# Norm weight spread by a matmul, bias tables read backwards, new rows loaded apart, probabilities turned ahead of the scores

### Which function is being tuned?

```python
h = rms_norm(x, ln1)                       # x * rsqrt(mean(x*x) + eps) * ln1
# attention: 3 groups (window, dilation) = (128,1), (512,4), (2048,16), 4 heads each
jd = i + nk - c                            # stream steps back from query i to key c, nk = 128
b_full = bias[:, jd]                       # relative-position bias, one row per head
s = einsum(q, k) * E**-0.5 + b_full        # masked where jd is not in 0..nk-1
p = exp(s - max(s)); den = sum(p); o = (p @ v) / den; lse = max + log(den)
# the three groups are weighted by softmax(lse) and summed
# sample: key and value lists = cached rows by stride, with the new token's row added at the end
```

### What was edited?

The first norm's weight was loaded by one DMA into all 128 partitions; now two rows of 512 elements are loaded into one partition each, TensorE multiplies them by a row of ones and ScalarE copies the two banks out. The bias vector was written 128 times to a DRAM scratch so that each partition could read it at its own offset; now the vector is built in the reverse order, each partition reads it straight from the small vector, and VectorE reads the table with a negative step. The sample's cached rows are loaded without the oldest one, so that the new token's row is loaded without waiting for them. In each step of the attention loop TensorE and VectorE turn and copy the probabilities before the scores instead of after. Four of the retention weights are loaded once the last head's group weights have arrived (step 84 of GpSimd's loop) instead of after the last scores (step 78).

```diff
+    ones = view("ones", OB, 128, F32, 1)
+    grow = view("grow", OB + 512, 512, F32, 1)
+    grow2 = view("grow2", OSC + 4096, 512, F32, 1)
...
     # TensorE
+        pe.wait_ge(*at("ones"))
+        pe.wait_ge(*at("gr"))
+        for i in range(2):
+            b = gbank(("gt", i), ("gt", i))
+            T.matmul(bank(b), lhsT=ones, rhs=(grow, grow2)[i], start=True, stop=True).then_inc(*pe_gemm("gtp", i))
...
         for s in range(NIT):
-            if s + 2 < NU:
-                pe_scores(s + 2)
             h, x_ = value_step(s)
             if h is not None and x_ < 16:
                 pe_turn(h, x_)
+            if s + 2 < NU:
+                pe_scores(s + 2)
...
     # ScalarE, ahead of the first squares
+        for i in range(2):
+            act.wait_ge(*at("gtp", i))
+            A.copy(out=gt1[:, 512 * i:512 * (i + 1)], in_=bank(bank_of["gt", i])).then_inc(*act_ev("gt", i))
...
     # VectorE
-                                         in1=bias[g][:, 256 - nk:256].unsqueeze(1).broadcast_to([128, k, nk]), op0=ALU.mult, op1=ALU.add)
+                                         in1=bias[g][:, 0:nk][:, ::-1].unsqueeze(1).broadcast_to([128, k, nk]), op0=ALU.mult, op1=ALU.add)
...
         for s in range(NIT):
-            if s + 2 < NU:
-                dve_scores(s + 2)
             h, x_ = value_step(s)
             if h is not None and x_ < 16:
                 dve_turned(h, x_)
+            if s + 2 < NU:
+                dve_scores(s + 2)
...
     # GpSimd
-            if s == 78:
-                pool.wait_ge(*at("sco", 79))
+            if s == 84:
+                pool.wait_ge(*at("wsi", 3))
                 for j in range(2, 6):
                     load_ret(j)
...
     # SyncE
-        sp.wait_ge(*at("tsk"))
-        src = tskew[4 * g + h, 127:127 + 128 * 382].rearrange("(c n) -> c n", n=382)[:, 0:256]
+        sp.wait_ge(*at("tvo"))
+        src = bass.AP(tensor=tvec.tensor, offset=383 * (4 * g + h), ap=[[1, 128], [1, 256]])
         Y.dma_start(out=bias[g], in_=src).then_inc(*bias_in[g]("bias", g, h, by=16))
...
-        Y.dma_start(out=smk[n % 2].rearrange("p (b e) -> p b e", b=4),
-                    in_=ck[g][:, 0:WINS[g]:DILS[g], hs].rearrange("b m e -> m b e")).then_inc(*smk_in[n % 2]("krest", n, by=16))
-
-    def sp_new_row(n):
-        h, g = n // 3, n % 3
-        sp.wait_ge(*at("krest", n))
+        Y.dma_start(out=smk[n % 2][1:128, :].rearrange("p (b e) -> p b e", b=4),
+                    in_=ck[g][:, DILS[g]:WINS[g]:DILS[g], hs].rearrange("b m e -> m b e")).then_inc(*smk_in[n % 2]("krest", n, by=16))
         sp.wait_ge(*(at("kvo", "smK", 2) if g == 2 else at("kvo", "smA", h)))
...
         for g in range(3):
-            Y.dma_start(out=bufs[g], in_=cv[g][b, 0:WINS[g]:DILS[g], :]).then_inc(*land[g]("vrest", g, b, by=16))
-        for g in range(3):
-            sp.wait_ge(*at("vrest", g, b))
+            Y.dma_start(out=bufs[g][1:128, :], in_=cv[g][b, DILS[g]:WINS[g]:DILS[g], :]).then_inc(*land[g]("vrest", g, b, by=16))
             sp.wait_ge(*at("kvo", "smV", g))
             Y.dma_start(out=bufs[g][0:1, :], in_=vs[g][b, WINS[g] - 1:WINS[g], :]).then_inc(*land[g]("vrow", g, b, by=16))
...
         Y.dma_start(out=cf, in_=cf_d[:, :]).then_inc(*c_cf("cf", by=16))
+        Y.dma_start(out=grow, in_=ln1g[0:1, 0:512]).then_inc(*c_gt("gr", by=16))
+        Y.dma_start(out=grow2, in_=ln1g[0:1, 512:1024]).then_inc(*c_gt("gr", by=16))
         load_x(0)
         Y.dma_start(out=identb, in_=cb_d[:, :]).then_inc(*c_cb("cb", by=16))
-        Y.dma_start(out=gt1, in_=ln1g[0:1, :].broadcast_to([128, D])).then_inc(*c_gt("gt", by=16))
...
-            if t == 14:
-                sp.wait_ge(*at("tvo"))
-                Y.dma_start(out=tskew.rearrange("u (c n) -> u c n", n=383),
-                            in_=tvec[:, :].unsqueeze(1).broadcast_to([12, 128, 383])).then_inc(*c_ts("tsk", by=16))
...
     # constants
-            ohg[bk[j], 383 * g + 255 - j] = 1.0
-            ohg[32, 383 * g + 255 - j] = 0.0
+            ohg[bk[j], 383 * g + 127 + j] = 1.0
+            ohg[32, 383 * g + 127 + j] = 0.0
```

More of the change, by code:

```diff
@@ L144, in build_once @@
     tvec = dscr("tvec", [12, 383])
-    tskew = dscr("tskew", [12, 128 * 383])
     lscr = dscr("lscr", [4, 64, 128])
@@ L207, in build_once @@
     attT = view("attT", OA, 4 * NT, BF16).rearrange("p (k n) -> p k n", k=4)
-    c_cf, c_cb, c_rb, c_ohg, c_ohs, c_gt, c_tv, c_ts = [
-        board.line("c_" + n) for n in ("cf", "cb", "rb", "ohg", "ohs", "gt", "tv", "ts")]
+    c_cf, c_cb, c_rb, c_ohg, c_ohs, c_gt, c_tv = [
+        board.line("c_" + n) for n in ("cf", "cb", "rb", "ohg", "ohs", "gt", "tv")]
     x_in = sigs("x_in", 7)
@@ L1431, in dve_program @@
     def dve_program():
+        V.memset(ones, 1.0).then_inc(*dve_h("ones"))
         V.memset(rbx, 1.0).then_inc(*dve_h("rb1"))
@@ L1435, in scaled @@
             rows = rows_of(t)
-            dve.wait_ge(*at("gt"))
+            dve.wait_ge(*at("gt", 1))
             dve.wait_ge(*at("rs", t))
@@ L1983, in sp_program @@
                     sp_new_first(n)
-                if s == NEW_AT[n] - 3:
-                    sp_new_row(n)
             if s % 20 == 18 and s < NU:
```

### Where does the old version spend its time?

One profiled execution on the slowest core, in us unless ns is written; L12 is line 12 of the kernel. 1 busy time (PEld: TensorE's weight loads), 2 busy tenths in 40 slices (PEclk: granted clock), 3 DMA queues, 4 the chain that ended last, 5 costly groups with the idle time before them and its releaser, 6 DMA issues.

```text
span 1672.2 us, 26398 instructions; the slowest of 8 cores (1630.2 to 1672.2 us)
## 1 busy us (share of the span) xinstructions
PE 1450.6 (87%) x8809; PEld 775.5 (46%) x8917; DVE 819.4 (49%) x1548; ACT 596.7 (36%) x1320; POOL 267.0 (16%) x332
## 2 busy tenths in 40 slices
PE   4968997879528699998999998999999999999775
PEld 2435554545424454444555554554444444454332
DVE  2114445676524255555343436555645654655555
ACT  4535554445301346666312214421121022013443
POOL 2100003142232134554100001100000000000000
PEclk9989998999758789999999999999999999999999
DMA  9852232331550224110822024534998887670111
GB/s 218 136 93 100 79 92 56 69 64 41 97 108 31 79 49 106 33 43 19 165 51 51 1 53 143 113 65 72 163 173 150 169 178 118 161 185 22 55 63 64
DMA packets 63767, 155.84 MB, mean 93 GB/s; under 512 B 14098, under 2 KB 39371, under 8 KB 58644
## 3 DMA queue, kind: packets, MB, share of 16 engines
q0 software_dynamic: 10544, 43.52, 17.1%
q1 hardware_dynamic: 51556, 66.63, 14.1%
q10 hardware_dynamic: 1536, 43.99, 11.6%
HBM read 176.63 MB, written 67.36 MB: 146 GB/s over the span
## 4 chain that ended last, share of the span: by engine, by line
PE 65%; DVE 9%; DMA 9%; issue 8%; ACT 3%; ACTq 2%; SPq 2%; POOL 1%; DVEq 0%; POOLq 0%
PE psum L290 58%; DMA xt<-x 4%; ACTq L267 2%; DVE sc L1350 2%; DMA ml<-lscr 1%; DVE xb L1598 1%; PE psum L685 1%; DVE si L1636 1%; ACT jk L1257 1%; SPq L1893 1%; DVE pT L1371 1%; PE psum L812 1%; DMA lscr<-stT 1%; DVE smq L1420 1%; DMA xr<-x 1%
## 5 line engine op out<-in xcount | busy, mean ns | idle before, releaser
L290 PE MATMUL psum<-h2T,wm 128*128 128x411 bf16 (+1 forms) x1280 | 230.6, 342 | 14.5 <-DVE rT L1607 14.4
L290 PE MATMUL psum<-wm,rT 128*128 128x512 bf16 (+1 forms) x1062 | 237.3, 380 | 1.4
L1598 DVE TENSOR_TENSOR xb<-psum,xb 128x512 f32<-128x512 f32 (+1 forms) x272 | 185.8, 690 | 44.3 <-DVE xb L1598 27.6
L290 PE MATMUL psum<-wr,hT 128*128 128x512 bf16 x741 | 178.8, 388 | 3.4 <-issue 1.3
L290 PEld LDWEIGHTS psum<-h2T,wm 128*128 128x128 bf16 x1280 | 125.1, 98 | 117.2 <-issue 22.9
L1607 DVE TENSOR_TENSOR rT<-psum,rl 128x411 bf16<-128x411 f32 (+1 forms) x160 | 91.9, 585 | 156.7 <-ACT rl L1241 156.7
L290 PEld LDWEIGHTS psum<-wm,rT 128*128 128x128 bf16 (+1 forms) x1088 | 104.5, 97 | 126.9 <-issue 4.5
L290 PE MATMUL psum<-hT,wqk 128*128 128x512 bf16 x611 | 150.1, 388 | 5.2 <-ACT q0T L1078 2.8
L1241 ACT ACTIVATE rl<-psum 128x411 f32<-128x411 f32 (+1 forms) x160 | 79.8, 513 | 160.9 <-PE psum L290 142.0
L290 PE MATMUL psum<-hT,t1w 128*128 128x411 bf16 (+1 forms) x640 | 119.2, 339 | 0.0
L290 PE MATMUL psum<-wv,hT 128*128 128x512 bf16 (+2 forms) x417 | 97.0, 385 | 15.0 <-ACT v__72 L1082 14.0
(11 more groups left out here) (208 smaller groups left out, 1963.7 us busy)
## 6 DMA issues: line engine op xcount, KB each, us to landing
ks<-ck ACTq DMA_DIRECT2D x16, 1023.5 KB, 35.2
vs<-cv ACTq DMA_DIRECT2D x16, 1023.5 KB, 29.5
wm<-w_up POOLq DMA_DIRECT2D x8, 1024.0 KB, 36.9
wm<-w_dn POOLq DMA_DIRECT2D x8, 1024.0 KB, 33.9
y<-xb SPq DMA_DIRECT2D x16, 512.0 KB, 2.6
kt<-rk SPq DMA_DIRECT2D x17, 432.0 KB, 3.3
xr<-x SPq DMA_DIRECT2D x14, 512.0 KB, 3.8
wr<-w_ret POOLq DMA_DIRECT2D x6, 1024.0 KB, 16.5
```

Source lines behind the costliest of these rows:

```text
L290: ins = T.matmul(out, lhsT=l, rhs=r, start=(i == 0), stop=(i == n - 1))
L1598: V.tensor_tensor(out=xv, in0=ps[0:rows, bank_of["dn", j, t, hf], :], in1=xv, op=ALU.add).then_inc(*dve_dn("dadd", j, t, hf))
```

### How fast was the old version?

| what | value |
|---|---|
| time, 3 runs | 1673.68, 1836.51, 1842.38 us |
| profiled execution: its own time | 1673.2 us |
| its span on the slowest core | 1672.2 us (cores 1630.2 to 1672.2) |
| TensorE (PE) busy | 1450.6 us, 87% |
| VectorE (DVE) busy | 819.4 us, 49% |
| ScalarE (ACT) busy | 596.7 us, 36% |
| GpSimd (POOL) busy | 267.0 us, 16% |
| PE busy, 20 to 130 us | 88.21 of 110 us, DMA share 0.77 |
| PE busy, 260 to 340 us | 68.64 of 80 us, DVE 53.11 |
| PE busy, 340 to 420 us | 66.96 of 80 us, DVE 54.16 |
| PE busy, 420 to 500 us | 33.41 of 80 us, granted clock 0.62, DMA share 0.56 |
| DVE score pass (L1350) | 84 times, mean 629 ns |

### What was predicted before the run?

The prediction took TensorE (87% busy) as the bound, with the change acting where it is not fed. Its terms summed to 45 us off 1673.2 us, less 2 us for overlapping gains: 1630 us, range 1605 to 1656 us.

### Did it help?

Change in run time: +8.4%.

The changed kernel took 1808.34, 1812.14 and 1812.29 us, the kernel before 1667.26 and 1673.68 us; executions in which one die ran at a lower clock (1952.7 us after, 1836.51 and 1842.38 us before) are left out here and in the ratio. The ratio is 1.084, with a 95% interval of 1.078 to 1.090. The profiled execution of the changed kernel took 1812.29 us, its span is 1810.5 us, 138.3 us more than before.

What follows compares the result with a forecast made beforehand.

Steps and rivals of the forecast that it cites:

- the new rows loaded beside the old ones take out most of two waits: 2 us: Sample row loads: loading new rows beside the cached ones removes most of two waits like the 1.25 us one, 2 us.
- the forecast's way to slower: Attention loop: backwards bias doubles VectorE's score pass (53 us), late retention weights stall next stage 5 us; 1688 us, chance 0.04.
- the norm weight: Kernel start: the first scaled tile waits 16.8 us for the weight's 512 KB broadcast; an earlier start gains 7 us.
- the late tile of x: Kernel start: a tile landing in 44.3 us, median 17.1, behind the 2.3 MB copy; removing that copy gains 12 us.
- Turning before the scores: Attention loop: value matmuls wait 27.4 us for turned probabilities; about half comes back, 13 us, nothing for the last head.
- The statistics of the last head without the weight loads beside them: Loop's end: statistics trips of 9.08 and 11.50 us fall to 3 us each; 14 us, counted as 11 us.

### Why was the prediction wrong?

The forecast was 1630 us, 2.6% faster. The kernel took 1812 us, 8.4% slower (interval 7.8 to 9.0%).

**The step that failed** is the smallest term of the sum, "the new rows loaded beside the old ones take out most of two waits: 2 us". It counted the wait that goes, and took the loads as unchanged. They were changed: to leave the new row's place free, each load went from partitions 0 to 127 to partitions 1 to 127. **That shape is the main cause of the loss.** The loads ran at 25 GB/s in place of up to 395 GB/s, on about one DMA engine of 16, and SyncE's next issue behind them, which had taken 0.6 us, took 14.5 us in the median and 36 us at most for the key rows. SyncE works in order, so the statistics, the value loads and the rotary tables stood behind it: 79.5 us lost in the attention loop and its end, 79.2 us from the first to the fourth round of sample values, less 20.2 us won at the start. The other runs leave only the shape as the cause. With nothing altered but each load cut into 112 and 15 partitions the kernel took 1639.3 us. With the row loads put back as they were it took 1638.9 us. With that part of the change alone the kernel before went from 1669.7 to 1815.7 us. With loads of 127 partitions but the row issued only after they had landed, it stayed at 1827.1 us, so it is not the order of issue. The profile before had no load of 127 partitions in it, so its rows could not have priced it; what could be seen was that the shape changed, and the forecast's way to slower did not name it. It named the bias read backwards, which cost nothing: VectorE's score pass has a median of 681 ns before and after. Nor did the late retention weights, the other half of that way, stall the sample rounds: on the mean of the eight cores these rounds took 42.2 us with the late weights and 42.5 us with the weights at their old place, the row loads being mended in both.

**The other terms**, read with the loads mended: 30 us (1669.7 to 1639.3 us, ratio 0.983), where 43 us had been forecast. On the mean of the eight cores the span fell by 29.0 us (1652.7 to 1623.7): 15.0 us at the start, 10.8 us in the loop, 3.4 us at its end.

- *The start, 7 us for the norm weight and 12 us for the late tile of x: 19 us.* The first score pass came 20.2 us earlier on the slowest core. The sum was right, its parts were not, so part of that is luck: the first turned tile came 1.9 us earlier (TensorE's first transposes at 17.6 against 19.5 us). The norm weight stood in SBUF at 8.6 us where it had landed at 18.0, but the first tile of x, now issued behind the two small rows (at 2.29 us instead of 1.52 us), landed at 13.8 us where it had landed by 6.8, so the tile became the wait; why 0.8 us in the queue made 7 us of landing was not tested. The rest came from the tiles of x: the longest landing fell from 44.3 to 19.0 us once the 2.3 MB copy and the 512 KB broadcast were gone. The other cores bear this out: on cores 0 and 6 the late tile had landed after 31.2 and 29.7 us, their first scores had started at 116.6 and 114.8 us, and they won only some 4 us.
- *Turning before the scores, 13 us of 27.4 us of waiting.* Over the same 173 value matmuls the wait fell from 27.4 to 15.4 us in the kernel with the cut loads, 12 us. On the path it was worth somewhat less: the last score pass of the kernel with the cut loads started 30.3 us earlier than before (412.4 against 442.7), of which the start had given 19.7 (112.9 against 132.6); 10.6 us are left for the whole loop. The reorder was not run alone.
- *The statistics of the last head without the weight loads beside them, 11 us.* Some 3 us were left of it. The two trips did fall, to 2.24 and 2.32 us where they had been 9.08 and 11.50. But the four DMA issues then stood directly ahead of GpSimd's scalings of the last head, and one VectorE multiply of two SBUF tiles, 0.89 us before, waited 13.8 us until GpSimd had finished. With the weights loaded at their old place the multiply took 0.89 us and the trips 9.43 and 14.42 us, and the kernel was as fast within the noise (ratio to the kernel before 0.984 against 0.983). On the mean of the eight cores GpSimd's scalings started 14.3 us sooner after the last score pass than before the change (27.2 against 41.5 us), and the first sample value product 3.4 us sooner (100.2 against 103.6 us). The forecast had seen the four issues ahead of the scalings, but took them, with the later weights beside the sample rows, for 3 us; it had nothing for the wait on VectorE.
- *The new rows without the wait, 2 us.* Not to be seen: 1639.3 us with the row issued at once, 1638.9 us with the row issued after the load had landed.

### What carries over to other kernels?

When a change shifts a tile by one row or leaves one out, look at the count of partitions of each DMA before counting what it saves: here 127 in place of 128 cost 173 us, and 112 + 15 cost nothing. A DMA that is issued in order is a resource of its own: a long issue in SyncE's rows, with the DMA share near one engine of 16, points at the load ahead of it, not at the DMA that shows the time. And when a transfer is moved out of one engine's way, look at what the engine that issues it does next.

### What did the runs show of the hardware?

- A load of 127 partitions by 2 KB took 10 us at 25 GB/s, and three of them issued one behind the other moved no more in all; three of 128 partitions ran at up to 395 GB/s. The next DMA on the same queue was held in its issue, 14.5 us in the median for a transfer of 2 KB and 10.5 us for one of 254 KB. Why the issue waits, and not only the landing, no run here isolates.
- GpSimd and VectorE held each other up at the last head: a VectorE operation with two SBUF inputs waited 13.8 us, and one of 128x16 elements 19.4 us, for a run of GpSimd multiplies of 0.5 to 1 us each, while copies from PSUM within such a run took 0.4 us, as elsewhere. The Trainium skill, "SBUF — State Buffer", section "SBUF: two separate sides", says that such a VectorE operation and a GpSimd operation that reads SBUF lock each other out for a whole instruction. The trace agrees on who waits, but here the wait lasted for a run of over ten GpSimd instructions.
- Whether VectorE got in between two of them depended on what GpSimd did ahead: with four DMA issues directly ahead of the run it waited to its end (13.8 us on each of the eight cores), with the issues some 40 us earlier it got in after less than a microsecond. Moving the four loads, there and back, makes the wait and takes it away. Moving them also shifts the start of the run, so that it is the issues themselves is likely and not isolated, and how the chip decides it is not shown.
